# Tiles of 64, 32 and 32 columns for the large experts, with selection and the first transposes moved

## What was changed

In the large experts the first 64 slots go through one tile of 64 columns, and the remaining two tiles keep 32 columns. The transposes of half 0 go to the output banks and the first up bank, and on TensorE they, and the index product of expert 1, come behind the gate product of half 1, whose up product waits for their read-out. On VectorE the selection masks of the next expert are made ahead of the product of the half, for all experts.

```diff
+TILES = ((0, 64), (64, 96))
...
+        def turn_place(j, b):
+            bank_ = ((OUT_BANK, OUT_BANK + 1, UP_BANK) if j == 0 else (GATE_BANK, GATE_BANK + 1, GATE_BANK + 2))[b // 5]
+            return ps[:, bank_, b % 5 * MANY:(b % 5 + 1) * MANY]
...
-                if kind == 0 and j:
+                if kind == 0 and j == 1:
+                    pe.wait_ge(e_silu, 1)
+                if j > 1 and kind == 0 or j == 1 and kind:
                     pe.wait_ge(e_turned_act, j)
                     pe.wait_ge(e_turned_dve, j)
...
-                        for g in range(3):
-                            pe.matmul(o[g * GROUP:(g + 1) * GROUP, :], xe[q % 2][:, k, g * GROUP:(g + 1) * GROUP], w[:, at:at + CH],
+                        for t0, t1 in TILES:
+                            pe.matmul(o[t0:t1, :], xe[q % 2][:, k, t0:t1], w[:, at:at + CH],
                                       start=(k == 0), stop=(k == KD - 1), skip_group_check=True)
...
-                for g in range(3):
-                    pe.matmul(o[g * GROUP:(g + 1) * GROUP, :], h[:, g * GROUP:(g + 1) * GROUP], w[:, i * 256:(i + 1) * 256],
+                for t0, t1 in TILES:
+                    pe.matmul(o[t0:t1, :], h[:, t0:t1], w[:, i * 256:(i + 1) * 256],
                               start=(first and i != 1), stop=last, skip_group_check=True)
...
             def slots_path():
-                for j in range(HALVES):
-                    gate_or_up(j, 0)
+                gate_or_up(0, 0)
+                gate_or_up(0, 1)
+                gate_or_up(1, 0)
+                hidden_transposes(0)
+                index(1)
+                for j in range(1, HALVES):
+                    if j > 1:
+                        gate_or_up(j, 0)
                     gate_or_up(j, 1)
-                    if j:
-                        down_half(j - 1, (0, 1, 2))
+                    down_half(j - 1, (0, 1, 2))
                     hidden_transposes(j)
...
-                    product(j)
-                    turned_read(j)
                     n = j // 2 + 1
                     if j % 2 == 0 and n < E:
                         select(n)
+                    product(j)
+                    turned_read(j)
+                    if j % 2 == 0 and n < E:
                         row_numbers(n)
```

More of the change, by code:

```diff
@@ L351, in turned, with turn_bank @@
             return (qf[:, 1536:1536 + width], sq[:, 0:width], obuf[:].rearrange("p a b -> p (a b)")[:, 0:width])[part]
+        def turn_place(j, b):
+            bank_ = ((OUT_BANK, OUT_BANK + 1, UP_BANK) if j == 0 else (GATE_BANK, GATE_BANK + 1, GATE_BANK + 2))[b // 5]
+            return ps[:, bank_, b % 5 * MANY:(b % 5 + 1) * MANY]
+        def turn_bank(j, part):
+            bank_ = ((OUT_BANK, OUT_BANK + 1, UP_BANK) if j == 0 else (GATE_BANK, GATE_BANK + 1, GATE_BANK + 2))[part]
+            return ps[:, bank_, 0:(5, 5, 4)[part] * MANY]
         def ring_unit(i):
@@ L1226, in hidden_transposes @@
                 for b in range(BLOCKS):
-                    at = (b % 5) * MANY
-                    mm = pe.transpose(ps[:, GATE_BANK + b // 5, at:at + n],
+                    mm = pe.transpose(turn_place(j, b)[:, 0:n],
                                       hidden_[0:n, :].rearrange("t (p b) -> t b p", b=BLOCKS)[:, b, :], ident[0:n, 0:n])
@@ L1304, in slots_path @@
                         back_transposes()
-                    if j:
-                        down_half(j - 1, (3,))
+                    down_half(j - 1, (3,))
                 down_half(HALVES - 1, (0, 1, 2, 3))
@@ L1643, in turned_read @@
                 act.wait_ge(e_turn, j + 1)
-                act.activation(turned(j, 0), ps[:, GATE_BANK, 0:5 * MANY], ACT.Copy)
-                act.activation(turned(j, 2), ps[:, GATE_BANK + 2, 0:4 * MANY], ACT.Copy).then_inc(e_turned_act, 1)
+                act.activation(turned(j, 0), turn_bank(j, 0), ACT.Copy)
+                act.activation(turned(j, 2), turn_bank(j, 2), ACT.Copy).then_inc(e_turned_act, 1)
             def read_out(q):
@@ L2416, in turned_read @@
                 dve.wait_ge(e_turn, j + 1)
-                dve.tensor_copy(turned(j, 1), ps[:, GATE_BANK + 1, 0:5 * MANY]).then_inc(e_turned_dve, 1)
+                dve.tensor_copy(turned(j, 1), turn_bank(j, 1)).then_inc(e_turned_dve, 1)
             def read_out(q):
```

## The computation

```python
D_MODEL, SEQ, N_EXPERTS, TOP_K, D_FF_EXPERT = 1024, 256, 8, 2, 3584

def swiglu(h, w_gate, w_up, w_down):
    return (jax.nn.silu(h @ w_gate) * (h @ w_up)) @ w_down

def moe_swiglu(h, w_router, w_gate, w_up, w_down):
    t = h.reshape(-1, D)
    top_val, top_idx = lax.top_k((t @ w_router).astype(jnp.float32), TOP_K)
    top_w = jax.nn.softmax(top_val, axis=-1)
    gates = jnp.sum(jax.nn.one_hot(top_idx, N_EXPERTS) * top_w[..., None], axis=1)
    y = jnp.zeros_like(t)
    for e in range(N_EXPERTS):
        y = y + gates[:, e:e + 1] * swiglu(t, w_gate[e], w_up[e], w_down[e])
    return y.reshape(Bn, S, D)
```

## Baseline

| | before |
|---|---|
| time, median of three | 1349.93 us |
| profiled execution, its own time | 1349.81 us |
| its span | 1347.9 us |
| TensorE matmul busy (PE) | 1290.4 us, 96% |
| TensorE weight loads busy (PEld) | 718.5 us, 53% |
| VectorE (DVE) / ScalarE (ACT) busy | 319.1 us / 292.6 us |
| moved by DMA | 433.48 MB, mean 322 GB/s |
| chain that ended last | PE 73%, DMA 18%, DVE 3%, ACT 2% |

### Profiler output for the unedited kernel

One profiled execution on the slowest core, in us unless ns is written; L12 is line 12 of the kernel. 1 busy time (PEld: TensorE's weight loads), 2 busy tenths in 40 slices (PEclk: granted clock), 3 DMA queues, 4 the chain that ended last, 5 costly groups with the idle time before them and its releaser, 6 DMA issues.

```text
span 1347.9 us, 23978 instructions
## 1 busy us (share of the span) xinstructions
PE 1290.4 (96%) x10894; PEld 718.5 (53%) x10894; DVE 319.1 (24%) x548; ACT 292.6 (22%) x554; POOL 75.8 (6%) x130
## 2 busy tenths in 40 slices
PE   7999999999999998999999989799999999889998
PEld 4886788887687553345333535233354354433345
DVE  2555554443466321001100100001000010010012
ACT  4545444442543210100111100010101100101010
POOL 2041000000112020000000000000000000000000
PEclk9999999999999998999999998999999999999999
DMA  9424465517134497999999999999999999999993
GB/s 360 139 79 188 141 249 204 187 63 283 76 118 164 177 414 298 419 371 409 423 423 408 422 424 407 424 422 410 423 416 422 411 417 423 404 422 422 418 425 161
DMA packets 76092, 433.48 MB, mean 322 GB/s; under 512 B 5940, under 2 KB 10740, under 8 KB 66900
## 3 DMA queue, kind: packets, MB, share of 16 engines
q1 hardware_dynamic: 73476, 423.11, 77.7%
q0 software_dynamic: 2512, 8.80, 1.8%
HBM read 427.02 MB, written 4.86 MB: 320 GB/s over the span
## 4 chain that ended last, share of the span: by engine, by line
PE 73%; DMA 18%; DVE 3%; ACT 2%; SPq 2%; POOL 1%; issue 1%; DVEq 0%; ACTq 0%
PE ps L1215 20%; DMA wmem<-in_w_exp_down_dram 14%; PE ps L1244 13%; PE ps L1209 4%; PE ps L799 4%; PE ps L923 4%; PE ps L1239 3%; PE ps L1051 3%; PE ps L1053 3%; DMA wmem<-in_w_exp_gate_dram 3%; PE ps L1052 3%; PE ps L1228 2%; SPq L708 1%; PE ps L1077 1%; PE ps L1075 1%; PE ps L1076 1%
## 5 line engine op out<-in xcount | busy, mean ns | idle before, releaser
L1215 PE MATMUL ps<-wmem,stage 128*32 128x448 f32 x1728 | 219.9, 543 | 1.6 <-DVE stage L2385 0.8
L1217 PE MATMUL ps<-wmem,stage 128*32 128x448 f32 x576 | 219.8, 543 | 0.0
L1215 PEld LDWEIGHTS ps<-wmem,stage 128*32 128x32 f32 x1728 | 72.6, 111 | 144.2 <-issue 140.9
L1215 PE MATMUL ps<-wmem,vbuf 128*32 128x448 f32 x1152 | 145.6, 539 | 1.2 <-DMA wmem<-in_w_exp_up_dram 1.2
L1217 PE MATMUL ps<-wmem,vbuf 128*32 128x448 f32 x384 | 145.5, 539 | 0.0
L2403 DVE TENSOR_TENSOR hT<-ps,hT 96x448 f32<-96x448 f32 (+1 forms) x42 | 23.7, 612 | 507.5 <-PE ps L1217 342.2
L1244 PE MATMUL ps<-wmem,qkT 128*32 128x256 f32 x1710 | 125.7, 379 | 3.5 <-DMA wmem<-in_w_exp_down_dram 3.4
L1246 PE MATMUL ps<-wmem,qkT 128*32 128x256 f32 x570 | 125.5, 379 | 0.0
L1209 PE MATMUL ps<-wmem,vbuf 128*64 128x448 f32 x256 | 98.6, 541 | 6.9 <-DMA wmem<-in_w_exp_up_dram 6.7
L1244 PEld LDWEIGHTS ps<-wmem,qkT 128*32 128x32 f32 x1710 | 73.9, 110 | 51.9 <-issue 9.2
L1211 PE MATMUL ps<-wmem,vbuf 128*64 128x448 f32 x256 | 98.6, 541 | 0.0
(11 more groups left out here) (301 smaller groups left out, 1916.6 us busy)
## 6 DMA issues: line engine op xcount, KB each, us to landing
wmem<-in_w_exp_gate_dram SPq DMA_DIRECT2D x64, 1792.0 KB, 34.9
wmem<-in_w_exp_up_dram SPq DMA_DIRECT2D x64, 1792.0 KB, 30.4
wmem<-in_w_exp_down_dram SPq DMA_DIRECT2D x32, 2048.0 KB, 31.0
wmem<-in_w_exp_down_dram SPq DMA_DIRECT2D x32, 1536.0 KB, 29.7
wmem<-in_w_in_dram SPq DMA_DIRECT2D x4, 3072.0 KB, 17.3
wmem<-in_w_ff_up_dram SPq DMA_DIRECT2D x5, 2048.0 KB, 8.7
wmem<-in_w_ff_gate_dram SPq DMA_DIRECT2D x5, 2048.0 KB, 8.0
wmem<-in_w_ff_down_dram SPq DMA_DIRECT2D x5, 2048.0 KB, 7.8
```

Of the source, the lines that this page charges most:

```text
L1215: pe.matmul(o[g * GROUP:(g + 1) * GROUP, :], xe[q % 2][:, k, g * GROUP:(g + 1) * GROUP], w[:, at:at + CH], start=(k == 0), stop=(k == KD - ...
L1217: mm = pe.matmul(o[MANY:P, :], xe[q % 2][:, k, i * GROUP:(i + 1) * GROUP], w[:, beside:beside + CH], start=(k == 0), stop=(k == KD - 1), s ...
```

## A guess before measuring

Weight transfers bound most of the expert phase, TensorE its start; waits of 2.40 and 1.14, slow passes 1.9 and transposes 0.5, less 0.5 us left, net about 5.4 us, tiles nothing: likeliest 1344.5 us, range 1340.5 to 1350.

## Timing with the edit

Change in run time: +53.8%.

The changed kernel took 2075.39 us (median of four runs, 2074.36 to 2076.34), and the kernel before 1349.53 us beside it. The ratio is 1.5375, with a 95% interval from 1.5354 to 1.5396.

The account below looks back on a forecast made before the run.

Parts of the forecast that it names:

- the step that failed: In the large experts, 64 columns beside two of 32 stream in the same time as four of 32; worth nothing.
- the slow case: Gate, up and down passes: tiles of unlike width do not overlap, about 2400 us; three chances in ten.
- the weight transfers set the pace: Most of the expert phase, from 540 us on: DMA share about 1.0, so TensorE time saved there buys nothing.
- The two waits of TensorE: First half of expert 0: 2.40 us for the product, 1.14 us for turned reads and selection, both taken away.
- the slow transposes: First half of expert 0: an estimated 0.5 us counted as saved too.
- the 1.9 us of slow passes: Expert 0, next gate product, 524.88 to 529.02: six passes lose 1.9 us, saved as TensorE should not fall to 1.2 GHz.

## Review

### Why the prediction was wrong

The main cause of the slowdown is that column tiles of unlike width (64 and 32, the only pair measured) did not run side by side on TensorE. A 64-column tile beside two of 32 fills the array on paper, but in the trace the wide tile made its two passes (a float32 matmul appears as two) and the two narrow ones came after it: a group, which is the wide and the two narrow tiles with both passes, took 1.77 us in a gate or up product, where four narrow tiles had taken 0.75 us, and 1.13 us in a down product, where they had taken 0.43. With the four narrow tiles put back and all else of the change kept, the kernel took 1345.55 us instead of 2075.39. The sum fits: 480 gate and up groups at 1.02 us more and 420 down groups at 0.70 us more are about 784 us. Against the run with the narrow tiles back, TensorE's busy time rose by 769 us (1285.8 to 2054.6), and its idle time fell by 39 us (59.0 to 19.7), since it no longer waited for weights: the waits on their transfers, 38.8 us in that run, are gone. That leaves 730 us.

Point by point:

- **The tiles, the step that failed.** The prediction took as likeliest that 64 columns beside two of 32 stream in the same time as four of 32, "if they still run side by side". They did not: the narrow tiles started 0.90 us after the wide one (501.27 and 502.17), where four narrow tiles start within 0.05 us of each other. The kernel before held no group of mixed widths, but it held a hint: the first matmul after a change of width, between large and small experts, took 0.51 or 0.52 us of the chain instead of 0.37, nearly the 0.54 us that one matmul lasts, so it hardly overlapped the ones ahead of it. The prediction read this and gave the slow case three chances in ten; the hint deserved more, as these were the only rows that bore on the question. The Trainium skill ("TensorEngine Tiling (Array Packing)", Key Properties) says that a change of tiling mode drains the engine. The traces agree, at 0.13 to 0.14 us for each change between 64 and 32 columns, and in them the two widths behave as two modes even at places in the array that don't touch.
- **The price of the slow case.** The prediction's other case, in which tiles of unlike width don't overlap, had the mechanism right and its time, 2400 us, too high. It took each pass for two late steps of 0.51 or 0.52 us. In the trace both passes of one tile stay together, so a gate or up group has two changes of width and not four, and lost 1.02 us instead of the forecast 1.32; a down group lost 0.70 instead of 1.0, an estimate for which it named no row. And it left out the 39 us of idle time that went away with the waits for weights.
- **What the loss is made of.** Mostly the empty half of the array, not the change. Of the 1.02 us of a gate or up group, 0.75 us are two more passes of 0.376 us each and 0.27 us the two changes; of the 0.70 us of a down group, 0.43 and 0.27. Over all groups that is some 541 us for the empty half and 243 us for the changes. With the same tiles grouped by width, so that two thirds of the changes were gone, the kernel still took 1913.61 us: 162 us less, two thirds of 243. With wide tiles in pairs and narrow ones in fours in the gate and up products, the array full in each turn (a kernel for timing alone, which leaves out one of three side products), it took 1356.24 us in one run, and each change of width cost 0.14 us. 160 blocks with two changes are 45 us at that price; TensorE's busy time rose from 1285.8 to 1320.3 us, less than that, as the run with four narrow tiles throughout had some passes at the lower clock and this one had none in these products. 10.7 us reached the end. What TensorE does in the 0.14 us is not shown.
- **What bounds the phase.** That the weight transfers set the pace after the first expert was right for the kernel before, at a DMA share of 1.01 or 1.02 from 600 to 1300 us. A loss of this size turned that round: in the kernel after, the DMA share is 0.45 in the stretch from 520 to 540 us, and the chain that ended last is 95% TensorE.
- **The moves.** The gain from the moved transposes and index product and the early selection was right in kind and too large in size: forecast 5.4 us, and with the narrow tiles back 3.7 us. The two waits of TensorE, 2.40 and 1.14 us, shrank to one of 0.67 us, and the slow transposes and index product, 2.12 and 1.01 us, took 1.88 and 0.53 us, 0.7 us less: together 3.6 us. The term that failed is the 1.9 us of slow passes, which TensorE should no longer have had. After the moved transposes and that wait of 0.67 us the granted clock still fell to 0.50: the next passes came 0.75 us apart, at 1.2 GHz. So the slow passes only moved, from 524.88 to 539.57 us.

### What to carry to other kernels

When column tiles share the array, keep them all of one width: a wide tile of 64 beside narrow ones of 32 left half of the array idle in each turn here, whatever the smaller count of instructions saved. Where two widths are needed, fill the array with one before going to the other, so that only the change itself is paid (0.14 us here). A row of the old trace in which the first matmul after a change starts late is a warning about every place where the new kernel will make that change.

### What the runs showed of the hardware

- Weight loads of another width did not go ahead in the background: in the changed kernel they began at most 0.01 us before their matmul, after 0.70 to 0.73 us without a weight load. In the run with wide tiles in pairs and narrow ones in fours, the loads for the next pass of narrow tiles behind narrow ones came after 0.25 us without one, while the matmuls ahead were still running.
- With four narrow tiles the granted clock fell to 0.50 after transposes, an index product and a wait of 0.67 us. In the changed kernel the same transposes, index product and wait at 609 to 612 us were followed by wide and narrow tiles 0.90 us apart, and the granted clock stayed at 1.00 from 612 to 616 us:

```profile
609.34 1.87 PE L1240 MATMUL ps<-con,hT 96*128 96x96 f32 x14
611.05 0.53 PE L1175 MATMUL ps<-con,osq 128*128 128x1 f32 x4
...
612.25 1.46 PE L1228 MATMUL ps<-wmem,stage 128*64 128x448 f32 x3 [0.67 <-ACT qkT L1661]
...
613.15 0.56 PE L1230 MATMUL ps<-wmem,stage 128*32 128x448 f32 x1
```

No run tells why the clock fell in the one case and not in the other.
